# Squares of an MLP on ScalarE, and a new order of the work around them

## What was changed

It does these things. ScalarE squares a relu tile into `squared` or `first_squared` in full precision and then rounds that to AH with a copy; VectorE's multiplication is gone. VectorE's subtraction for AL comes behind the split of a weight chunk and the block sums of an earlier tile (in the first quarter, behind the relu of the next unit for the first tiles). The block sums of a tile come one unit later, so that of the last tile falls among the seven products, as do the roundings of the last two. The second MLP uses banks 6 and 7 for its fifth and sixth unit and takes the sums and the spread of its norm at the places where the first MLP does. GpSimd makes the first 16 steps of the weight sums as 5, 5, 4 and 2 behind the four pairs of the mixer, in place of four times 4.

```diff
@@ -721,11 +721,13 @@
 
         def seven_act(act, use, c, g):
             for i, banks in enumerate(SEVEN_BANKS):
+                if i == 1:
+                    sums_high(act, g, 3)
                 split_halves_hi(act, c + 6 + i, 7 * g + i)
                 for b in banks:
                     use.next(b)
                 if i == 0:
-                    sums_high(act, g, 3)
+                    sums_high(act, g, 2)
 
         def sums_high(act, g, k):
             act.wait_ge(S("s_step"), 16 * g + 4 * k + 4)
@@ -747,12 +749,15 @@
                 dve.wait_ge(S(f"acc_free{last[0]}"), last[1])
             return last
 
-        def seven_dve(dve, use, c, q, layer):
+        def seven_dve(dve, use, c, q, layer, done):
             g = SEVEN * layer + q
             for i, banks in enumerate(SEVEN_BANKS):
-                split_halves_lo(dve, c + 6 + i, 7 * g + i)
                 if i == 1:
                     sums_low(dve, g, 3)
+                split_halves_lo(dve, c + 6 + i, 7 * g + i)
+                if i == 0:
+                    sums_low(dve, g, 2)
+                    activation_sums(dve, g, 3, done)
                 for n, b in enumerate(banks):
                     u = use.next(b)
                     dve.wait_ge(S(f"acc_full{b}"), u)
@@ -788,6 +793,8 @@
 
         WEIGHT_SUMS = tuple((g, to, k) for g in range(2 * SEVEN) for to, k in ((0, 0), (0, 2), (2, 2), (2, 3), (3, None), (3, 0), (1, None), (1, 1)))
 
+        STEPS_BEFORE = (0, 5, 10, 14, 16)
+
         def weight_sum_step(pool, n):
             g, to, k = WEIGHT_SUMS[n]
             if n:
@@ -803,8 +810,8 @@
         def quarter_at(c0, layer, q):
             return FFN_AT[layer][q]
 
-        def ffn_bank(layer, q, j):
-            return j + 2 if layer == 0 and q == 0 and j in (4, 5) else j % 4
+        def ffn_bank(q, j):
+            return j + 2 if q == 0 and j in (4, 5) else j % 4
 
         def split_after(q, j):
             if q == 0 and j < 4:
@@ -824,20 +831,17 @@
                         chunk_ready(pe, cj + 1)
                         ws = [columns(cj + k // 2, k % 2) for k in range(4)]
                         ready = x_tiles(pe, m)
-                        at = 6 if layer else 7
-                        units(pe, use, range(4), ws, X, 1, ready, (0, at))
+                        units(pe, use, range(4), ws, X, 1, ready, (0, 7))
                         pre_sums_pe(pe, m)
-                        units(pe, use, range(4), ws, X, 0, ready, (at, at + 1))
+                        units(pe, use, range(4), ws, X, 0, ready, (7, 8))
                         pre_spread_pe(pe, m)
-                        if layer:
-                            units(pe, use, range(4), ws, X, 0, ready, (7, 8))
                         continue
                     if q == 0 and j == 2:
                         continue
                     chunk_ready(pe, cj)
                     for k in range(2):
                         left = 0 if k else 2 if q == 0 and j == 4 else 1
-                        units(pe, use, [ffn_bank(layer, q, j + k)], [columns(cj, k)], X if j < 8 else A, left,
+                        units(pe, use, [ffn_bank(q, j + k)], [columns(cj, k)], X if j < 8 else A, left,
                               a_tile if j == 8 and k == 0 else None)
                         if layer and q == 1 and j < 4 and k:
                             for t in (j, j + 1):
@@ -859,23 +863,38 @@
             if not layer:
                 post_norm_pe(pe, m)
 
+        def square_of(seven, j):
+            return (first_squared[:, j, :], HALF) if seven and j < 4 else (squared[:, j % 2, :], T)
+
+        def low_of_square(dve, j, done, seven):
+            square, n = square_of(seven, j)
+            dve.wait_ge(S("a_hi"), done + j + 1)
+            nc.vector.tensor_tensor(AL[:, j, :n], square[:, :n], AH[:, j, :n], ALU.subtract).then_inc(S("a_lo"), 1)
+
         def ffn_act(act, use, c0, m, layer):
             for q in range(QUARTERS):
                 c = quarter_at(c0, layer, q)
                 for j in range(8 if layer or q < SEVEN else 16):
-                    b = ffn_bank(layer, q, j)
-                    if q < SEVEN and j > 4:
-                        sums_high(act, SEVEN * layer + q, j - 5)
+                    b = ffn_bank(q, j)
+                    g, seven, done = SEVEN * layer + q, q < SEVEN, 8 * QUARTERS * layer + 8 * q
                     if j < 8:
                         act.wait_ge(S(f"acc_free{b}"), use.next(b))
-                        n = HALF if q < SEVEN and j < 4 else T
-                        nc.scalar.activation(AH[:, j, :n], relu[:, j % 2, :n], ACT.Square).then_inc(S("a_hi"), 1)
+                        if g + j // 6:
+                            act.wait_ge(S("s_step"), 16 * g + (4 * (j - 5) if j >= 6 and seven else 0))
+                        if done + j > 1:
+                            act.wait_ge(S("a_lo"), done + j - 1)
+                        square, n = square_of(seven, j)
+                        nc.scalar.activation(square, relu[:, j % 2, :], ACT.Square).then_inc(S("a_square"), 1)
+                        act.wait_ge(S("a_square"), done + j + 1)
+                        nc.scalar.activation(AH[:, j, :n], square[:, :n], ACT.Copy).then_inc(S("a_hi"), 1)
                     elif q == QUARTERS - 1:
                         square_f(act, m, j - 8, use, b)
                     else:
                         use.next(b)
                     if split_after(q, j):
                         split_hi(act, c + split_after(q, j))
+                    if seven and j in (5, 6):
+                        sums_high(act, g, j - 5)
                     if layer and q == 1 and j in (1, 3):
                         turn_h_act(act, j - 1)
                         turn_h_act(act, j)
@@ -893,38 +912,34 @@
                 c = quarter_at(c0, layer, q)
                 g, seven = SEVEN * layer + q, q < SEVEN
                 for j in range(8 if layer or seven else 16):
-                    b = ffn_bank(layer, q, j)
+                    b = ffn_bank(q, j)
                     if j < 8:
                         u = use.next(b)
                         dve.wait_ge(S(f"acc_full{b}"), u)
                         if j >= 2:
-                            dve.wait_ge(S("a_lo"), done + j - 1)
+                            dve.wait_ge(S("a_square"), done + j - 1)
                         nc.vector.scalar_tensor_tensor(relu[:, j % 2, :], bank[b][:], 0.0, rB[:], ALU.max,
                                                        ALU.mult).then_inc(S(f"acc_free{b}"), 1)
-                        dve.wait_ge(S(f"acc_free{b}"), u)
-                        n, square = T, squared[:, j % 2, :]
-                        if seven and j < 4:
-                            n, square = HALF, first_squared[:, j, :]
-                        if g + j // 6:
-                            dve.wait_ge(S("s_step"), 16 * g + (4 * (j - 5) if j >= 6 and seven else 0))
-                        nc.vector.tensor_tensor(square, relu[:, j % 2, :], relu[:, j % 2, :], ALU.mult).then_inc(S("a_square"), 1)
-                        dve.wait_ge(S("a_square"), done + j + 1)
-                        dve.wait_ge(S("a_hi"), done + j + 1)
-                        nc.vector.tensor_tensor(AL[:, j, :n], square[:, :n], AH[:, j, :n], ALU.subtract).then_inc(S("a_lo"), 1)
-                        if seven and j > 4:
-                            sums_low(dve, g, j - 5)
-                        if seven and j >= 4:
-                            activation_sums(dve, g, j - 4, done)
+                        if q == 0 and 0 < j < 4:
+                            low_of_square(dve, j - 1, done, seven)
+                        if split_after(q, j):
+                            split_lo(dve, c + split_after(q, j))
+                        if seven and j in (6, 7):
+                            sums_low(dve, g, j - 6)
+                        if seven and j in (5, 6, 7):
+                            activation_sums(dve, g, j - 5, done)
+                        if q or j > 2:
+                            low_of_square(dve, j, done, seven)
                     else:
                         for tokens in range(2):
                             after_added(dve, layer, tokens, (j - 8) // 4, (j - 8) % 4 // 2)
                         add_to_f(dve, use, b, j - 8, q == 0)
                         if q == QUARTERS - 1 and j in (12, 14):
                             post_sum_dve(dve, m, j // 2 - 6)
-                    if split_after(q, j):
+                    if j >= 8 and split_after(q, j):
                         split_lo(dve, c + split_after(q, j))
                 if seven:
-                    seven_dve(dve, use, c, q, layer)
+                    seven_dve(dve, use, c, q, layer, done)
                 elif layer:
                     out_by_token_dve(dve, use, c, q)
 
@@ -1622,7 +1637,7 @@
             pool.wait_ge(*nth("nt_n", p + 1))
             nc.gpsimd.tensor_tensor(chunked(W[4]), chunked(W[4]), table(K_EYE2), ALU.add).then_inc(S("e1"), 1)
```

(2 more changed lines are left out.)

## The computation

```python
def rms_norm(x, g, eps=NORM_EPS):
    y = x * lax.rsqrt(jnp.mean(x * x, axis=-1, keepdims=True) + eps)
    return y * g

def sq_relu_mlp(x, w_in, w_out):          # w_in 1024 x 4096, w_out 4096 x 1024
    return jnp.square(jax.nn.relu(x @ w_in)) @ w_out

for layer in range(DEPTH):
    ...
    h = h + rms_norm(m, norm_mix_post[layer])
    f = sq_relu_mlp(rms_norm(h, norm_ffn_pre[layer]), ffn_w_in[layer], ffn_w_out[layer])
    h = h + rms_norm(f, norm_ffn_post[layer])
```

## Where the time went without the edit

| | before |
|---|---|
| profiled execution, its own time | 1474.87 us |
| span of its trace | 1473.1 us |
| TensorE busy | 1430.8 us, 97% |
| VectorE busy | 951.9 us, 65% |
| ScalarE busy | 566.5 us, 38% |
| mean granted clock of TensorE | 0.982 |
| first MLP, second MLP | about 346 to 668, 1120 to 1473 us |
| the square on VectorE, `squared` or `first_squared` | 64 x 0.69 us |
| the square on ScalarE, 128x512 | 0.63 us |
| rounding of 128x1024 and 128x2048 on ScalarE | 1.06 and about 1.9 us |
| low half of a chunk on VectorE, 128x2048 | about 2.28 us |
| the four block sums of one tile on VectorE | 1.6 us together |

### One profiled run, no edit

One profiled execution on the slowest core, in us unless ns is written; L12 is line 12 of the kernel. 1 busy time (PEld: TensorE's weight loads), 2 busy tenths in 40 slices (PEclk: granted clock), 3 DMA queues, 4 the chain that ended last, 5 costly groups with the idle time before them and its releaser, 6 DMA issues.

```text
span 1473.1 us, 23174 instructions
## 1 busy us (share of the span) xinstructions
PE 1430.8 (97%) x10082; PEld 1198.5 (81%) x10082; DVE 951.9 (65%) x1266; ACT 566.5 (38%) x674; POOL 101.2 (7%) x113
## 2 busy tenths in 40 slices
PE   9999999998999999999999999999998999999997
PEld 6777878786798989987788888888887878888786
DVE  7858686767876768653765545355447876868654
ACT  6554545434433334322343332332434433433322
POOL 0000010013000000001200010000113000000000
PEclk9989999997999999999999999999998999999999
DMA  5234242442558434522217364273370352434332
GB/s 187 73 88 121 73 150 74 145 119 82 184 182 234 172 115 143 186 95 77 87 57 233 111 199 143 97 224 108 113 230 29 130 185 86 172 114 164 137 112 60
DMA packets 29622, 194.90 MB, mean 132 GB/s; under 512 B 3345, under 2 KB 7441, under 8 KB 9937
## 3 DMA queue, kind: packets, MB, share of 16 engines
q1 hardware_dynamic: 24752, 140.17, 26.9%
q0 software_dynamic: 4768, 53.25, 13.9%
HBM read 191.31 MB, written 52.43 MB: 165 GB/s over the span
## 4 chain that ended last, share of the span: by engine, by line
PE 86%; DVE 7%; DMA 2%; ACT 2%; issue 2%; POOL 1%; DVEq 0%; POOLq 0%
PE bank L387 17%; PE bank L393 16%; PE bank L390 16%; PE bank L715 2%; PE bank L718 2%; PE bank L719 2%; PE bank L688 2%; PE bank L692 2%; PE bank L691 2%; PE bank L1708 2%; PE bank L1714 2%; PE bank L1711 2%; PE bank L1022 2%; PE bank L401 2%; PE bank L1029 1%
## 5 line engine op out<-in xcount | busy, mean ns | idle before, releaser
L387 PE MATMUL bank<-XH,WH 128*128 128x512 f32 x944 | 379.1, 402 | 15.2 <-DVE XL L480 12.6
L390 PE MATMUL bank<-XL,WH 128*128 128x512 f32 x944 | 370.9, 393 | 0.0
L393 PE MATMUL bank<-XH,WL 128*128 128x512 f32 x944 | 370.7, 393 | 0.0
L345 DVE TENSOR_TENSOR WL<-raw,WH 128x2048 fp32r<-128x2048 f32 (+1 forms) x87 | 194.5, 2239 | 116.6 <-ACT WH L339 116.6
L387 PEld LDWEIGHTS bank<-XH,WH 128*128 128x128 f32 x944 | 179.6, 190 | 60.5 <-issue 20.3
L390 PEld LDWEIGHTS bank<-XL,WH 128*128 128x128 f32 x944 | 179.8, 190 | 37.9 <-issue 1.9
L393 PEld LDWEIGHTS bank<-XH,WL 128*128 128x128 f32 x944 | 179.2, 190 | 38.5
L339 ACT ACTIVATE WH<-raw 128x2048 fp32r<-128x2048 f32 (+1 forms) x87 | 162.1, 1867 | 106.9 <-DMA raw<-weights 106.9
L872 ACT ACTIVATE AH<-relu 128x512 fp32r<-128x512 f32 (+1 forms) x64 | 35.3, 551 | 183.1 <-DVE relu L902 183.1
L352 ACT ACTIVATE WH<-raw 128x1024 fp32r<-128x1024 f32 x42 | 44.4, 1058 | 129.6 <-DMA raw<-weights 68.5
L358 DVE TENSOR_TENSOR WL<-raw,WH 128x1024 fp32r<-128x1024 f32 x42 | 51.4, 1224 | 61.8 <-ACT WH L352 61.8
(11 more groups left out here) (371 smaller groups left out, 2779.2 us busy)
## 6 DMA issues: line engine op xcount, KB each, us to landing
raw<-weights SPq DMA_DIRECT2D x101, 1024.0 KB, 4.8
sums_of_blocks<-weights POOLq DMA_DIRECT2D x24, 1024.0 KB, 8.0
raw<-sums_of_blocks SPq DMA_DIRECT2D x24, 1024.0 KB, 4.8
raw<-weights SPq DMA_DIRECT2D x8, 512.0 KB, 4.6
h<-x_fm SPq DMA_DIRECT2D x4, 512.0 KB, 8.2
out_tm<-h SPq DMA_DIRECT2D x8, 256.0 KB, 2.6
rc<-ret_const POOLq DMA_DIRECT2D x1, 1536.0 KB, 8.3
pp<-pairs POOLq DMA_DIRECT2D x4, 199.0 KB, 7.6
```

Of the source, the lines that this page charges most:

```text
L345: nc.vector.tensor_tensor(WL[i][:, :n], raw[i][:, :n], WH[i][:, :n], ALU.subtract).then_inc(S("w_lo"), 1)
L387: mm = pe.matmul(bank[b][:], wh, xh, start=(k == 0), stop=False)
L390: mm = pe.matmul(bank[b][:], wh, xl, start=False, stop=False)
L393: mm = pe.matmul(bank[b][:], wl, xh, start=False, stop=(k == len(xs) - 1))
```

## On the chip

The changed kernel takes 1486.82 us, the median of four runs (1483.47 to 1489.32), against 1470.12 us before (1466.99 to 1474.74, also four). The ratio is 1.01 with a 95% interval of 1.0074 to 1.0126: slower by about 16.7 us. The forecast was 1478 us, between 1466 and 1484.

What follows compares the result with a forecast made beforehand. TensorE, busy 1430.8 of 1473.1 us, was taken as the bound. Losses of 4.4 + 2 + 6.6 = 13 us, less 2 for GpSimd and about 2 for small waits, gave +9: 1478 us, 8 times in 10 between 1466 and 1484.

Steps and rivals of the forecast that it cites:

- The price of a late tile in the first quarters: First quarters of both MLPs: VectorE starts behind, the tile comes about 3.3 us later than now, twice; 6.6 us lost.
- the gains of 4 us: Over the kernel: 2 us less for GpSimd's weight sums and about 2 us less for small waits that go.
- The later quarters: Second and third quarters: 2.2 us stall each in the first MLP, about 1 us each in the second; 6.4 us.
- The forecast chain: First MLP, second quarter: VectorE sits through square, copy and split; unit 7's tile at 490.6, needed at 488.4, stall 2.2 us.
- Later quarters of the second MLP: Second MLP: TensorE comes to the tile about 0.9 us later, so about 1 us lost in each of two quarters.
- GpSimd's two steps fewer: Last pair's weight sums: two steps in place of four remove TensorE's 2.2 us wait, worth about 2 us.
- small waits that go: TensorE's small waits disappear, one of them of 1.1 us before a sum into fT; gain about 2 us.

## Review

### Why the prediction was wrong in its size and right in its sign

**What was forecast and what failed.** The forecast was a loss of 13 us from tiles of squares that come late (6.6 in the first quarters of the two MLPs, 6.4 in the later ones), less 4 us of gains, so about 9 us; the median rose by 16.7. Two steps failed. The price of a late tile in the first quarters left out TensorE's clock: 9.7 us were lost there in place of 6.6. And the gains of 4 us do not show in the times: the kernel with only GpSimd's new steps and the second norm's new order took 1471.6 us against 1470.2. The later quarters, 6.4 forecast, cost 7.1. So the losses alone come to 16.8 us in the traces, and with no gain against them to the measured 16.7; that it fits so closely is chance, with medians that are known to a few us.

**The main cause.** VectorE runs its list in order, and the change puts the low half of a weight chunk, which needs ScalarE's rounding of that chunk, ahead of the block sums and of the low part of the square. ScalarE reaches that rounding only after square and copy. (In the second quarter of the first MLP the rounding for unit 6 ended no later than before, at 480.5 against 480.9 us on one clock: VectorE comes to it too early.) VectorE therefore idles about 3 us at each such unit (107 us before the 38 splits of the two MLPs, against 36 in the kernel before), with ready work behind it, and the last tiles of squares reach TensorE late: 12.9 us of waits on them against 0.7. With only the split moved behind the sums and the low part, all else of the change in place, that idle time fell to 46 us, the waits to 0.9 and the kernel took 1461.7 us in place of 1486.8. The traces of the two differ by 23.8 us: 8.7 lie in the first MLP and 10.1 in the second, but 4.9 lie ahead of the first MLP, where the two kernels are the same. So this one place is worth some 19 us by the traces; the 25 of the times may hold such a difference too. With the multiplication given back to VectorE and the new order kept the kernel took 1487.2 us; so in this order it makes no difference who squares.

**The forecast chain.** It was forecast that VectorE would sit through square, copy and split, and that in the second quarter of the first MLP the tile of unit 7 would be done at 490.6 us and TensorE stall 2.2 us. It was done at 491.65 with everything 1.45 us later, so at 490.2 on the scale of the forecast, and the stall was 1.7 us. From the first product on the squares to the first on the block sums, this quarter took 2.0 us longer and the third 1.6. This step held.

**Later quarters of the second MLP.** About 1 us each was forecast. Each took 1.75 us longer (18.07 us in place of 16.32 for the same stretch, both times), with 0.7 us of wait on the square and about 0.6 on a split half of weights that came late behind it. Mis-sized by 0.7 us, twice.

**First quarters: the term that was too small.** The forecast took a tile 3.3 us later as 3.3 us lost, twice. In the first MLP the waits were indeed 3.1 us longer (4.9 against 1.8 us), but the stretch took 4.9 us longer. In the second MLP the waits were 2.1 us longer (3.4 us, against one of 1.3 for a weight split before), and the stretch took 4.8 us longer. The rest, 1.8 and 2.7 us, is TensorE's clock: after a wait of 1.48 us and during and behind one of 3.38 us it was granted 0.50, the level of 1.2 GHz, from 402 to 408 us, and again behind the wait in the second MLP, from 1184 to 1190 us, with 6 matmuls in 2 us where there are 10 at 1.00:

```profile
1184.19 0.80 PE L688 MATMUL bank<-WH,AH 128*128 128x512 f32 x1 [3.05 <-DVE AL L872]
```
```profile
1186.00:1188.00 2.00, 2.00 (x6) 1.54 (x5) 1.90 (x4) 0.00 (x0) 0.00 (x0) 0.50 0.00 0
...
1194.00:1196.00 2.00, 2.00 (x10) 1.67 (x9) 1.02 (x2) 0.00 (x0) 0.00 (x0) 1.00 0.58 246
```

With the split moved, the granted clock was 1.00 in every window from 387 to 407 us, the same work of the first MLP. The forecast had counted no such cost, though the trace of before shows a clock of 0.50 after a like idle stretch (336 to 348 us, behind a wait of 2.2 us). The Trainium skill, "TensorE: Matmul & The Clock Gate", section "What's actually happening", has the array at 1.2 GHz when idle and 2.4 GHz when busy; the trace agrees, with 10 or 11 matmuls in 2 us against 19.

**What would be gained.** About 4 us was forecast from GpSimd's two steps fewer and from small waits that go. The wait for GpSimd's sums fell only from 2.2 to 1.4 us, because GpSimd, free of its DMAs, now waits for ScalarE's squares. The stretch from 305 us to the first MLP is shorter by the forecast 2 us all the same, by 2.3 in the trace of the changed kernel and 1.9 in that with the other parts alone, but that the size fits is luck: most of it is that the sixteen matmuls behind the shorter wait ran at a higher granted clock (before, 0.56 and 0.50, then the changed kernel, 1.00 and 0.74):

```profile
334.42 3.57 PE L401 MATMUL bank<-vec,sums 128*128 128x1 f32 x16 [2.19 <-POOL sums L508]
```
```profile
334.20 1.95 PE L401 MATMUL bank<-vec,sums 128*128 128x1 f32 x16 [1.43 <-POOL sums L508]
```

A wait of 1.1 us before a sum into fT went in the changed kernel. The norm's new order in the second MLP gave 2 us by about 1147 us, and with the other parts alone they were lost again by 1175 us, where TensorE waited 0.5 and 1.4 us for low halves of weights. In the times nothing of all this shows: with these parts alone the kernel took 1471.6 us against 1470.2 (ratio 1.0008, 0.9979 to 1.0037), which excludes a gain of 4 us but not one of 3.

**From the traces to the times.** The two profiled executions differ by 10.7 us, near the 9 that was summed, since in this pair 6.1 us came off the losses of 16.8 (2.3 at GpSimd's sums, about 2 at the second norm, 1.1 before fT, the rest in small steps); the medians differ by 16.7. The profiled execution of before was itself 4.7 us above the median of its kernel, that of the changed one 1.2 us below. A part of this is in work that no line of the change touches: from 80 to 100 us the granted clock of both profiled executions is near 0.74, and VectorE takes the first projection of the mixer's second pair out of its bank at 100.9 and 100.2 us; in the profiles of three of the trials the clock there is 1.00 and that comes at 96.1 to 97.9 us. The windows of the kernel before, and then of the trial with the split last (length, then PE, PEld, DVE, ACT and POOL busy with their instructions, granted clock, DMA share, GB/s):

```profile
80.00:90.00 10.00, 8.88 (x216) 7.80 (x208) 2.99 (x9) 3.12 (x2) 0.00 (x0) 0.75 0.01 3
90.00:100.00 10.00, 9.94 (x51) 7.02 (x46) 4.95 (x6) 7.58 (x11) 1.39 (x2) 0.73 0.59 156
```
```profile
80.00:90.00 10.00, 8.59 (x206) 6.65 (x198) 5.38 (x10) 4.64 (x5) 0.52 (x1) 1.00 0.31 108
90.00:100.00 10.00, 10.00 (x59) 8.10 (x60) 5.70 (x9) 7.42 (x11) 0.87 (x1) 1.00 0.54 105
```

The mean granted clock points the same way. The runs of the changed kernel have 0.979 to 0.983, ten runs of the kernel before 0.981 to 0.988 (mostly 0.984 to 0.987), those with the split last 0.987 to 0.989. An estimate, the missing share of the clock times the span: with the means of those runs 0.019 of 1485 us is 28 us and 0.015 of 1468 us is 22 us, so some 6 of the 16.7 us may be clock, rather fewer, as the share also counts stretches in which TensorE stands still. The two first quarters of the profile have 4.5 of them; where others fall in runs that left no trace stays open.

**Who squares, and in which order.** The two factors don't add. Over the median of the kernel that has only the other parts of the change (1471.6 us, itself known to 0.3%), ScalarE's squares in the old order cost 10.2 us, the new order with VectorE's multiplication 15.6, both together 15.2, and ScalarE's squares with the sums ahead of the low part and the split last gain 9.9. In the old order VectorE waits 1.3 us for square and copy 64 times (84 us against 0.8), where the multiplication took 0.69; the sums of the tile before, put between relu and low part, cover that wait in the units that have sums. With the split last the wait is left for 44 tiles, 51 us in all, where it does not hold TensorE up:

```profile
DVE AL L872 <- ACT AH L889: 50.9, 44, 1.4
```

The kernel with the split last is also faster than the one before, by 8.5 us in the medians and 13.1 in the traces. In its trace the first MLP is 1.8 us shorter, where waits of 1.0 and 0.7 us became one of 0.9, and the second 4.9, with about 2 us at the norm and waits of 1.3 and 1.1 us that went or shrank. Another 6.7 us lie ahead of the first MLP, 3.4 of them between 83 and 106 us, where the clock differs.

In the square and copy themselves there is nothing unexpected: for a ScalarE operation with immediate scale and bias the Trainium skill, "ScalarE: Activation LUTs", section "What ACT_TABLE_LOAD costs", gives 186 ns + 0.833 ns an element, an estimate of 0.61 us for 512 elements; the trace has 0.63, and the copy, which needs the square, starts 0.67 us after the square's start.

### What to carry to other kernels

An engine with a third of its time free can still be the one that is late: look at what stands behind each wait in its list, not at its busy share. When an operation moves to another engine, order the consumer's list so that work that is ready comes first, then the use of the moved result, and last what waits longest; in this kernel the split last with the sums still behind the low part was not enough (1481.8 us against 1461.7). A stall of TensorE of some microseconds in the middle of dense work can cost matmuls at 1.2 GHz behind it: here 3.1 us more of waiting cost 4.9, and 2.1 us more cost 4.8. Not every one does: behind a wait of 1.74 us in the second quarter the granted clock stayed at 1.00.

### What the runs showed of the hardware that was not expected

- Waits of 1.48 and 3.38 us, with 0.3 to 0.5 us of matmuls in each 2 us between 398 and 404 us, brought TensorE to 0.50 of its clock for about 6 us; waits of 0.35 and 3.05 us about 1182 us did the same, and in the kernel before one wait of 2.2 us at 332 us, behind dense work, was followed by 0.50.
- The changed kernel and the one with only VectorE's weight split moved are the same up to the first MLP. Through 80 to 100 us one profile has a granted clock of 0.72 and 0.77, the other 1.00, and the mixer's second pair begins at 100.2 us in the one and at 96.6 in the other: 3.6 us of a single run that no line of the kernel explains.
